# Turning attention outputs to features: transposing DMAs in place of identity matmuls

## What was changed

The fill T is taken out of TensorE's plan, with its matmuls and VectorE's copy, and so is the identity. SyncE waits until a unit is in its buffer and issues four DMAs with transpose, 128x128 bf16 each, from the buffer to the arena. VectorE waits for these before it writes the buffer again, and the first branch matmuls wait for them too. `turns_before` places each unit's turn in SyncE's program ahead of the first store whose fill comes after the unit's end; what is left at the end of a layer goes ahead of the next layer's first store.

```diff
-    for g in range(8):
-        plan[DONE_AT[("A", g)] + 9].append(Fill("T", ("A", g), 0, 0, 7))
...
-    end = n
-    for mix in "BC":
-        for g in range(8):
-            at = DONE_AT[(mix, g)] + 3
-            while at < end and not (at > 10 * len(tiles) and plan[at] and plan[at][0].kind in "PV" and plan[at][0].k0 == 2):
-                at += 1
-            bank = 13 - plan[at][0].bank if plan[at] else 6 + g % 2
-            plan[at].append(Fill("T", (mix, g), 0, 0, bank))
...
+def turns_before():
+
+    out = {}
+    for l in range(DEPTH):
+        units = sorted((at + (7 if mix == "A" else 0), MIXES.index(mix), g) for (mix, g), at in DONE_AT.items())
+        for n, items in enumerate(FILLS[l]):
+            for f in items:
+                if f.kind == "V" and f.k1 == 8:
+                    name = ("v", l) + f.name
+                elif f.kind == "P" and f.k1 == 8 and f.name[1] == "k":
+                    name = ("k", l, f.name[0]) + f.name[2:]
+                else:
+                    continue
+                while units and units[0][0] < n:
+                    _, m, g = units.pop(0)
+                    out.setdefault(name, []).append((l, MIXES[m], g))
+        first = next(x for x in STAGE if x[0] == "y" or x[1] == l + 1)
+        out[first] = [(l, MIXES[m], g) for _, m, g in units]
+    return out
...
+        s_turn = [dsem("turned_even"), dsem("turned_odd")]
...
+        def turns(l, mix, g):
+
+            return l * 12 + MIXES.index(mix) * 4 + g // 2 + 1
...
-            elif f.kind == "T":
-                mix, g = f.name
-                pe.wait_ge(AND.sem, AND.at("q", l, mix, g))
-                for c in range(4):
-                    mm = pe.matmul(out[:, c * 128:(c + 1) * 128], sqb[:, 2 + g % 2, c * 128:(c + 1) * 128], identb[:, :],
-                                   start=True, stop=True)
-                mm.then_inc(AUX.sem, AUX.done(("T", l, mix, g)))
...
             if c == 0:
-                pe.wait_ge(AND.sem, AND.at("o", l, MIXES[br], 6 + h))
+                pe.wait_ge(s_turn[h], 64 * turns(l, MIXES[br], 6 + h))
...
-                if g >= 2:
-                    dve.wait_ge(AUX.sem, AUX.at("T", l, mix, g - 2))
-                else:
-                    dve.wait_ge(AUX.sem, AUX.at("T", l, "A" if mix == "B" else "B", 6 + g))
+                dve.wait_ge(s_turn[p], 64 * (turns(l, mix, g) - 1))
...
             if g >= 2:
-                dve.wait_ge(AUX.sem, AUX.at("T", l, "A", g - 2))
+                dve.wait_ge(s_turn[p], 64 * (turns(l, "A", g) - 1))
...
-            elif f.kind == "T":
-                mix, g = f.name
-                c0, c1 = g % 2 * 512, (g % 2 + 1) * 512
-                dve.wait_ge(AUX.sem, AUX.at("T", l, mix, g))
-                dve.tensor_scalar(out=OT(MIXES.index(mix) * 4 + g // 2, c0, c1), in0=out, scalar1=0.125, scalar2=None,
-                                  op0=ALU.mult).then_inc(AND.sem, AND.done(("o", l, mix, g)))
...
+        def sync_turn(sp, l, mix, g):
+
+            sp.wait_ge(AND.sem, AND.at("q", l, mix, g))
+            for c in range(4):
+                q0 = g % 2 * 512 + c * 128
+                sp.dma_start(out=OT(MIXES.index(mix) * 4 + g // 2, q0, q0 + 128),
+                             in_=sqb[:, 2 + g % 2, c * 128:(c + 1) * 128], transpose=True).then_inc(s_turn[g % 2], 16)
...
             for i, n in enumerate(STAGE):
+                for unit in TURNS_BEFORE.get(n, ()):
+                    sync_turn(sp, *unit)
                 sem = s_st[i % NSTG]
```

More of the change, by code:

```diff
@@ L203 @@
 Fill.__doc__ = """Work of TensorE between the attention's steps: one piece of a group.
-kind: P or V (a part of a projection, matmuls k0 to k1), R (rotation), Q (square sums of a head), T (a unit's
-output turned to features on the partitions), M (column tiles k0 to k1 of a block of the modulation)."""
+kind: P or V (a part of a projection, matmuls k0 to k1), R (rotation), Q (square sums of a head), M (column tiles k0 to k1 of a block of the modulation)."""
 def fill_plan(last):
@@ L380 @@
 STAGE = stage_order()
+def turns_before():
[16 more added lines that the diff above has]
+    return out
+TURNS_BEFORE = turns_before()
 STAGE_NO = {n: i for i, n in enumerate(STAGE)}
@@ L400, in build @@
         perm_d = din("perm", [128, 128])
-        ident_d = din("ident", [128, 128])
         gsr_d = din("gsr", [128, 512])
@@ L427, in build @@
         permb = sb("permb", [128, 128], BF16)
-        identb = sb("identb", [128, 128], BF16)
         ones = sb("ones", [128, 128], BF16)
@@ L493, in build @@
         w_a = [dsem(f"weights_a{i}") for i in range(NSLOT)]
-        s_sm, s_cos, s_sin, s_lq, s_perm, s_ident = [dsem(n) for n in ("ld_sm", "ld_cos", "ld_sin", "ld_lq", "ld_perm",
-                                                                     "ld_ident")]
+        s_sm, s_cos, s_sin, s_lq, s_perm = [dsem(n) for n in ("ld_sm", "ld_cos", "ld_sin", "ld_lq", "ld_perm")]
         s_gs = [dsem("ld_gs0"), dsem("ld_gs1")]
@@ L786, in wait_fill @@
                 pe.wait_ge(LND.sem, LND.at("P", l, *prev.name))
-            elif prev.kind == "T":
-                pe.wait_ge(AND.sem, AND.at("o", l, *prev.name))
             else:
@@ L931, in tensor_program @@
             pe.wait_ge(s_perm, 16)
-            pe.wait_ge(s_ident, 16)
             for l in range(DEPTH):
@@ L1421, in dve_stream @@
                         dve_unit_norm(dve, l, g)
-                for f in FILLS[l][n]:
-                    if f.kind == "T":
-                        dve_fill(dve, l, f)
                 if n >= 2:
@@ L1428, in dve_stream @@
                 for f in FILLS[l][n]:
-                    if f.kind != "T":
-                        dve_fill(dve, l, f)
+                    dve_fill(dve, l, f)
                 if 0 < n <= NS and STEPS[n - 1].bias:
@@ L1588, in gpsimd_program @@
                     pool.dma_start(out=permb[:, :], in_=perm_d[:, :]).then_inc(s_perm, 16)
-                    pool.dma_start(out=identb[:, :], in_=ident_d[:, :]).then_inc(s_ident, 16)
                     pool.dma_start(out=cosT[:, :], in_=cos_d[:, :]).then_inc(s_cos, 16)
@@ L1765, in _prep @@
     gsr = np.ascontiguousarray(np.broadcast_to(I["g_subln"].reshape(1, 512), (128, 512)))
-    shared = dict(lqb=lqb, gsr=gsr, perm=perm, ident=8.0 * np.eye(128, dtype=np.float32), w_mod=tiles(I["w_mod"], 512), w_qkv=w_qkv,
+    shared = dict(lqb=lqb, gsr=gsr, perm=perm, w_mod=tiles(I["w_mod"], 512), w_qkv=w_qkv,
                   w_kvb=np.ascontiguousarray(w_kvb), w_gb=w_gb, w_o=tiles(I["w_out"], 512),
```

## What the kernel has to compute

```python
DEPTH = 4; D_MODEL = 1024; D_FF = 4096
...
        qa, ka, va, qb, kb, vb, qc, kc, vc, gates = project(h, w_in[l], b_gate[l])
...
        oa = diff_attention(qa, ..., lam, lam_init, g_subln[l])   # heads 4 x 128 = 512 features
        ob = gqa_attention(qb, ...)                               # heads 8 x 64 = 512 features
        oc = neighbourhood_attention(qc, ...)                     # heads 8 x 64 = 512 features
        xs = xs + ms[2] * merge(oa, ob, oc, gates, w_branch_a[l], w_branch_b[l], w_branch_c[l], w_out[l])
        h2 = rmsnorm(xs, g_norm2[l]) * (1.0 + ms[4]) + ms[3]
        xs = xs + ms[5] * sq_relu_mlp(h2, w_ff1[l], w_ff2[l])
...
def merge(oa, ob, oc, gates, w_ba, w_bb, w_bc, w_o):
    y = gates[:, :, 0] * (oa @ w_ba) + gates[:, :, 1] * (ob @ w_bb) + gates[:, :, 2] * (oc @ w_bc)
    return y @ w_o
```

## Where the time went without the edit

| what | value |
|---|---|
| three timed executions | 2862.56, 3068.83, 3167.8 us |
| profiled execution, its own time | 2869.62 us |
| span of its slowest core (core 2) | 2868.6 us |
| spans of the eight cores | 2852.1 to 2868.6 us |
| TensorE busy (matmuls) | 2739.6 us, 96% |
| ScalarE busy | 1548.2 us, 54% |
| VectorE busy | 1338.5 us, 47% |
| chain that ended last, share of TensorE | 85% |
| transfers of hardware queue q1 | 4.1% of 16 engines |
| transfers of software queue q0 | 43.0% of 16 engines |

### One profiled run, no edit

How to read it: one execution, slowest core, us unless ns; L and a number is a source line. 1 busy time by engine, 2 the same in 40 slices (tenths; PEclk the granted TensorE clock), 3 DMA queues, 4 the chain that set the end, 5 groups by cost and what they waited for, 6 DMA issues and landing times.

```text
span 2868.6 us, 57267 instructions; the slowest of 8 cores (2852.1 to 2868.6 us)
## 1 busy us (share of the span) xinstructions
PE 2739.6 (96%) x20704; PEld 1370.3 (48%) x20704; DVE 1338.5 (47%) x2282; ACT 1548.2 (54%) x1972; POOL 153.7 (5%) x292
## 2 busy tenths in 40 slices
PE   3999999999989999999999999999999999999998
PEld 1455554444445554444445555444444555544443
DVE  2565544541357454453146636444216664545412
ACT  4689842531379983252048997234206999525311
POOL 1100000000000000000000000000000000000000
PEclk9889989999999999999999999999999999999999
DMA  9754364444384544444456345444445731444442
GB/s 194 150 94 86 70 107 83 81 79 74 70 162 76 99 86 86 88 74 74 74 114 131 62 93 104 78 80 79 74 74 118 130 61 53 89 81 74 89 74 74
DMA packets 80107, 261.12 MB, mean 91 GB/s; under 512 B 21472, under 2 KB 31328, under 8 KB 60896
## 3 DMA queue, kind: packets, MB, share of 16 engines
q0 software_dynamic: 52864, 214.52, 43.0%
q1 hardware_dynamic: 26976, 42.94, 4.1%
HBM read 424.75 MB, written 41.94 MB: 163 GB/s over the span
## 4 chain that ended last, share of the span: by engine, by line
PE 85%; ACT 4%; DVE 4%; DMA 4%; issue 3%; POOL 0%; ACTq 0%; DVEq 0%; SPq 0%; POOLq 0%
PE psall L904 15%; PE psall L917 15%; PE psall L850 12%; PE psall L762 9%; PE psall L721 8%; PE psall L820 6%; PE psall L860 6%; PE psall L888 4%; PE psall L831 2%; PE psall L658 2%; ACT pring L1041 2%; DMA wring<-w_mod 2%; ACT pring L1038 1%; PE psall L613 1%; DMA nv<-stage 1%
## 5 line engine op out<-in xcount | busy, mean ns | idle before, releaser
L1041 ACT ACTIVATE pring<-psall,sm_s 128x1024 bf16<-128x1024 f32 x464 | 502.1, 1119 | 57.7 <-PE psall L721 50.5
L917 PE MATMUL psall<-arena,wring 128*128 128x512 bf16 x2048 | 452.5, 379 | 0.0
L904 PE MATMUL psall<-hT_s,wring 128*128 128x512 bf16 x2048 | 444.0, 379 | 0.0
L762 PEld LDWEIGHTS psall<-arena,pring 128*128 128x128 bf16 x6784 | 349.7, 99 | 145.0 <-issue 60.8
L762 PE MATMUL psall<-arena,pring 128*128 128x65 bf16 (+1 forms) x6784 | 410.8, 206 | 8.2 <-DVE raw L1308 4.3
L1038 ACT ACTIVATE pring<-psall 128x1024 bf16<-128x1024 f32 x384 | 391.8, 1024 | 35.1 <-PE psall L721 30.2
L721 PE MATMUL psall<-arena 64*128 64x256 bf16 (+2 forms) x2688 | 341.3, 311 | 26.7 <-ACT pring L1041 13.0
L850 PE MATMUL psall<-hT_s,wring 128*128 128x512 bf16 x1536 | 364.6, 380 | 0.0
L953 ACT ACTIVATE sqb<-xT_s 128x512 bf16<-128x512 f32 x144 | 88.4, 625 | 449.6 <-DVE xT_s L1457 443.4
L1111 ACT ACTIVATE rf<-psall,sm_s 128x512 f32<-128x512 f32 x192 | 132.0, 688 | 356.4 <-PE psall L850 356.4
L917 PEld LDWEIGHTS psall<-arena,wring 128*128 128x128 bf16 x2048 | 200.4, 98 | 241.6
(11 more groups left out here) (121 smaller groups left out, 2288.2 us busy)
## 6 DMA issues: line engine op xcount, KB each, us to landing
wring<-w_ff POOLq DMA_DIRECT2D x64, 1024.0 KB, 8.4
wring<-w_mod POOLq DMA_DIRECT2D x48, 1024.0 KB, 11.8
wring<-w_gb POOLq DMA_DIRECT2D x48, 768.0 KB, 7.5
wring<-w_qkv POOLq DMA_DIRECT2D x28, 1024.0 KB, 8.8
nv<-stage SPq DMA_DIRECT2D x72, 256.0 KB, 2.5
nkT<-stage SPq DMA_DIRECT2D x72, 256.0 KB, 4.3
wring<-w_o POOLq DMA_DIRECT2D x8, 1024.0 KB, 9.0
xT_s<-xT POOLq DMA_DIRECT2D x4, 1024.0 KB, 19.7
```

What stands on the lines that cost most here:

```text
L762: mm = pe.matmul(value_sums(mix, x, c % 4), pring[:, i % NP, x, e:e + 128], V_and_one(mix, kt, st.j, x), start=st.first and opens, stop=st ...
L904: mm = pe.matmul(bank(("F", l, j, h)), wv[:, k, j % 4 * 128:(j % 4 + 1) * 128], hT[:, k, h * 512:(h + 1) * 512], start=k == 0, stop=k == 7)
L917: mm = pe.matmul(bank(("E", l, c, h)), wv[:, j, :], arena[:, j * 1024 + h * 512:j * 1024 + (h + 1) * 512], start=j == 0, stop=j == 31)
L1041: act.activation(out=pring[:, i % NP, :, :], in_=ps[:, 2 * (i % 2):2 * (i % 2) + 2, :], func=AF.Exp, bias=smc("mb", st.col), scale=0.125). ...
```

## Forecast, written ahead of the run

TensorE and ScalarE were taken to bound attention together, TensorE alone dense work. Gains of 25.7, 3.2 and 2.5 us made 31.4, less 5 us for DMA waits 26; from 2866 that gave 2840 us, range 2815 to 2910.

## Measured

Change in run time: +1.7%.

The changed kernel is slower: the ratio of its time to that of the kernel before, from runs on the same chip, is 1.0171, with a 95% interval of 1.009 to 1.0252. Comparable executions took 2906.87 and 2917.55 us, against 2862.56 and 2864.1 us before. The profiled execution is the one of 2906.87 us.

What follows compares the result with a forecast made beforehand.

Steps and rivals of the forecast that it cites:

- the 5 us taken off for waits that the DMAs bring: Whole kernel: a deduction of 5 us for waits on the transposing DMAs, leaving 26 us net of a 31.4 us gain.
- the DMAs have room if they are quick: Mixer C: units end 8.7 us apart and a buffer is wanted again after some 18 us, enough for quick DMAs.
- the two windows of 40 us that the prediction read: TensorE and ScalarE busy 37.3 and 37.0 us where A and B are computed, 39.9 and 33.9 over C's projections.
- a saving of 31.4 us: Identity matmuls removed from TensorE: 25.7 us for B and C, 3.2 us for A, plus 2.5 us of waits for copies.
- The rival that was named: Mixer C: four transposing DMAs take 16 us, 32 units wait 5 us each, 160 us, about 3000 us; slower by over 2%: 0.24.
- The first branch matmuls of the merge, for which the prediction saw room enough: After C's last unit: its product ends at 1787.08 us and the first branch matmul over that half comes 23 us later.
- The 2.5 us for which TensorE had waited for VectorE's copies: TensorE: the removed copies had held it up for 2.5 us, all counted as gained.
- the 66 us of copies: VectorE: 96 copies removed, 66.3 us, said to count for little since VectorE is busy some 29 us of 40.

## Afterwards

### Why the prediction was wrong

The forecast was 2840 us (2815 to 2910), a gain of 26 us. Comparable executions took 2906.87 and 2917.55 us, 1.0171 times the time before (1.009 to 1.0252). The direction was wrong.

**The main cause** is one wait a layer in mixer C. The turn of its fourth unit (C3; a turn is the four transposing DMAs of a unit) is issued while GpSimd loads six blocks of weights, 5.25 MB as they land, for the modulation and the merge. The 16 DMA engines are full (share 1.01 to 1.02), and the turn lands 24 to 27 us after its issue in place of the 2.4 to 3.3 us at the median of quieter stretches from 1725 to 1755 us. VectorE wants C3's buffer for C5, two units on, and waits 16 to 17 us in three layers and 10.5 us in the last, 60.9 us in all; TensorE, whose next products need PSUM emptied, stands still for 57.5 us. C took 307.1 us over the four layers against 252.8 before, +54.3 us; A and B took 9.7 us less, the merge 1.1 us more. Three runs bear it out. With four buffers for C in place of two, the DMAs as late as ever, VectorE waited 6.7 us and the kernel took 2860.38 and 2876.28 us, beside 2861.33 to 2870.55 us of the kernel before on that chip. With only an eighth of each of the six weight blocks loaded it waited 2.2 us and took 2835.12 us. With the same bytes of weights in packets a quarter as large it waited 9.1 us and took 2861.62 us.

**Which step failed: the 5 us taken off for waits that the DMAs bring.** TensorE stood for 57.5 us behind these waits, and C grew by 54.3 us. The prediction said that the DMAs have room if they are quick, with 18 us until a buffer is wanted again, and for their quickness gave only the share of the hardware queue, 4.1% of the engines over the span. The 18 us were about right: C3 is in its buffer at 1763.0 us and C5 is ready to be written at 1777.7, 15 us later. What was not looked at is the DMA share of the stretch in which the turns run: in the kernel before it is 0.98 to 1.01 from 1750 to 1780, at the end of C, against 0.27 and 0.47 in the two windows of 40 us that the prediction read, the second of which runs into the burst. An average over the span says nothing of a queue's landing times in a burst.

**How the engines share.** From 1770 to 1791 us they moved 500 packets of weights (6 or 8 KB) and 511 of SyncE's queue, first two stores of new keys in packets of 2 KB, then the turns in packets of 256 bytes: one for one in the sum. A turn has 32 packets for each engine, behind 16 of the two stores; at 473 to 716 ns for each weight packet in between, an estimate is 48 × 0.6 = 29 us from when SyncE's queue moved again, at 1769.1, to 1798. The turn of C3 was through earlier, at 1794.0, since the weights ran out at about 1791.5: only 268 small packets had passed by 1791, and 756 passed in the next 3 us. From its first issue at 1764.4 to its last landing at 1794.0 the turn thus spent about 5 us in which SyncE's queue did not move, some 22 us of packets in turn with the weights, and 2.5 us with the weights through. By the Trainium skill, page DMA: Bandwidth & Descriptors, section Queues, rings and completion order, each engine goes round the queues packet by packet; the counts of this trace, 500 to 511, agree. The run with weight packets a quarter as large halved the landing, to between 10.9 and 13.6 us, with weights still being moved when the turns landed; why not to a third or less is open.

**The saving was oversized.** The prediction booked a saving of 31.4 us, and about 10 us came. It counted all of the identity matmuls of B and C and a quarter of A's, with TensorE as the tighter engine in B and C. That was read from a window of C; from 1640 to 1720 us of the kernel before, nearly all of it B of the third layer, TensorE and ScalarE are nearly level (39.12 and 38.31 us busy against 38.23 and 38.13):

```profile
1640.00:1680.00 40.00, 39.12 (x506) 22.02 (x504) 17.70 (x31) 38.23 (x39) 4.71 (x8) 1.00 0.67 126
1680.00:1720.00 40.00, 38.31 (x450) 20.39 (x447) 13.75 (x25) 38.13 (x37) 0.53 (x1) 1.00 0.24 61
```

With nothing turned at all in layers 1 to 3, A gave 1.1 to 1.6 us a layer, B 1.4 to 1.6, and C nothing beyond 0.5 us (one layer was 2.8 us longer). A and B agree with the changed kernel (9.7 us over four layers). In A and B ScalarE took over, which the prediction had said for A alone: TensorE's idle time for ScalarE's exponentials, over the whole span, rose from 20.1 to 30.7 us. In C the end is set by the burst, before the change too: the DMA engines are full for 30 us, TensorE idles for 3 us and its granted clock is 0.50 in the next window of 10 us; with the burst cut to an eighth C takes 234.8 us against 252.8. Of the two, whether the late weights or the idle time and the clock set C's end was not told apart.

**The rival that was named came out only in part.** The prediction's way to slower had every transposing DMA keep the queue for 4 us, a figure that no row stood behind, and every unit of C wait, 160 us in all. In quiet stretches a turn's DMA is issued in 1.2 us and lands in 2.4 to 3.3 us at the median, and of C's eight units only C5 waits. The transposition itself is a small part: plain copies of the same blocks, untransposed, landed as late in the burst (27.5 us) and the kernel still took 2897.58 us, with 45.8 us of waits in place of 60.9 (one execution, on another chip).

**What held.** The first branch matmuls of the merge, for which the prediction saw room enough, never waited to speak of (the merge is 1.1 us longer). The 2.5 us for which TensorE had waited for VectorE's copies are gone, and the 66 us of copies were worth no more than the few microseconds in A and B. SyncE's order was no hindrance of its own: with the burst cut, the same order and the same 1.2 us an issue brought 2.2 us of waits. One reading of mine fell on the way: the waiting unit was taken for C6, and turning C4 to C7 on TensorE left the time 1.0168 times that before (1.0152 to 1.0185), as C5 still waited for C3. The run that turns C2 and C3 on TensorE as well was not made.

### What to carry to other kernels

Before work goes from an engine to small DMAs, read the DMA share in the windows in which they will run and not over the span: in a burst of large weight packets a DMA of 256-byte packets paid about a large packet for each small one here, and its landing grew from some 3 us to 24 to 27. Count the landing in the burst against the time until its buffer is wanted again; one more pair of buffers turned 60.9 us of waits into 6.7, and in B, where a buffer is wanted only after more than 20 us, landings of 15 to 17.5 us cost nothing. Work taken from an engine that is 93 to nearly 100% busy is worth only what the next engine leaves: here 10 of 38.6 us.

### What the runs showed of the hardware

- The DMA engines served the two queues one for one by packets over 21 us, 500 to 511, although the packets differed 3 to 32 times in size.
- A transposing DMA of 128x128 bf16 took SyncE 1203 ns to issue, against 586 ns for the plain copy of the same block, and landed after 2.2 us at the least, against 1.7. In a burst one issue took up to 5.8 us.
- In the third layer's burst nothing of SyncE's queue moved from 1762.4 to 1769.1 us, though two stores and three of the turn's DMAs were issued by then; the cause is open.
- TensorE did next to nothing from 1779 to 1795 us; its granted clock was 0.57 in the 10 us from 1780, 0.50, the lower level, in the 10 us from 1790, 0.56 in those from 1800 and 1.00 from 1810 on.
